# Moving a scale-row accumulation from the second stream's start into the context stream

**Trace summary.** One profiled execution on the slowest core, in us unless ns is written; L12 is line 12 of the kernel. 1 busy time (PEld: TensorE's weight loads), 2 busy tenths in 40 slices (PEclk: granted clock), 3 DMA queues, 4 the chain that ended last, 5 costly groups with the idle time before them and its releaser, 6 DMA issues.

```text
span 2539.3 us, 30959 instructions
## 1 busy us (share of the span) xinstructions
PE 2508.7 (99%) x11974; PEld 2047.7 (81%) x11974; DVE 1946.3 (77%) x2685; ACT 1273.2 (50%) x1754; POOL 98.8 (4%) x143
## 2 busy tenths in 40 slices
PE   8999999999999999999999999999999999999998
PEld 6778777888888888888888888778888888888887
DVE  6776776887776777566978768998985887998866
ACT  6544544545553444455456644436565454455654
POOL 0000000000000000000200000200000000200000
PEclk9999999999999999999999999999999999999999
DMA  9887798566556666676555568654446879544454
GB/s 351 307 308 261 252 317 279 196 215 216 194 182 239 234 241 242 234 258 230 182 164 165 171 244 290 236 166 150 157 145 245 292 257 348 198 147 153 149 190 174
DMA packets 350594, 570.15 MB, mean 225 GB/s; under 512 B 18224, under 2 KB 202800, under 8 KB 346608
## 3 DMA queue, kind: packets, MB, share of 16 engines
q1 hardware_dynamic: 343216, 532.84, 61.2%
q0 software_dynamic: 6512, 34.59, 3.8%
q10 hardware_dynamic: 720, 0.75, 0.1%
HBM read 559.69 MB, written 8.41 MB: 224 GB/s over the span
## 4 chain that ended last, share of the span: by engine, by line
PE 91%; DVE 3%; DMA 3%; ACT 1%; issue 1%; POOL 0%; SPq 0%; DVEq 0%; ACTq 0%
PE acc L587 27%; PE acc L589 27%; PE acc L588 27%; PE aux L1236 2%; PE aux L1261 1%; DVE w_lo L575 1%; DVE rows_u L2142 1%; PE aux L1018 1%; PE aux L1385 1%; DMA xr_s<-x_mid 1%; DMA xr_s<-c_mid 1%; PE aux L1246 1%; DMA rows_in<-in_w_mod 1%; PE aux L880 1%; ACT w_hi L567 0%
## 5 line engine op out<-in xcount | busy, mean ns | idle before, releaser
L575 DVE TENSOR_TENSOR w_lo<-raw,w_hi 128x1024 fp32r<-128x1024 f32 x808 | 990.6, 1229 | 446.5 <-ACT w_hi L567 444.5
L567 ACT ACTIVATE w_hi<-raw 128x1024 fp32r<-128x1024 f32 x808 | 847.1, 1059 | 870.2 <-PE acc L589 806.2
L587 PE MATMUL acc<-w_hi,h_hi 128*128 128x512 f32 x2240 | 893.1, 399 | 15.6 <-DVE w_lo L575 15.6
L589 PE MATMUL acc<-w_hi,h_lo 128*128 128x512 f32 x2240 | 875.4, 391 | 0.0
L588 PE MATMUL acc<-w_lo,h_hi 128*128 128x512 f32 x2240 | 874.3, 390 | 0.0
L587 PEld LDWEIGHTS acc<-w_hi,h_hi 128*128 128x128 f32 x2240 | 422.1, 188 | 120.9 <-issue 26.6
L589 PEld LDWEIGHTS acc<-w_hi,h_lo 128*128 128x128 f32 x2240 | 421.6, 188 | 90.1
L588 PEld LDWEIGHTS acc<-w_lo,h_hi 128*128 128x128 f32 x2240 | 422.5, 189 | 83.7
L587 PE MATMUL acc<-w_hi,u_hi 128*128 128x512 f32 x800 | 318.8, 398 | 1.5 <-DVE w_lo L575 1.4
L589 PE MATMUL acc<-w_hi,u_lo 128*128 128x512 f32 x800 | 312.1, 390 | 0.0
L588 PE MATMUL acc<-w_lo,u_hi 128*128 128x512 f32 x800 | 311.8, 390 | 0.0
(11 more groups left out here) (356 smaller groups left out, 2016.8 us busy)
## 6 DMA issues: line engine op xcount, KB each, us to landing
raw<-in_w_in SPq DMA_DIRECT2D x631, 512.0 KB, 4.7
raw<-in_w_mod SPq DMA_DIRECT2D x112, 512.0 KB, 6.2
raw<-in_w_out SPq DMA_DIRECT2D x96, 512.0 KB, 4.7
rows_in<-in_w_mod SPq DMA_DIRECT2D x80, 512.0 KB, 6.7
raw<-in_w_rnn_out SPq DMA_DIRECT2D x32, 512.0 KB, 4.6
raw<-in_w_o SPq DMA_DIRECT2D x32, 512.0 KB, 5.7
raw<-in_w_attn_out SPq DMA_DIRECT2D x16, 512.0 KB, 5.7
xr_s<-x_mid POOLq DMA_DIRECT2D x4, 1024.0 KB, 13.7
```

The costliest lines, as they stand in the source:

```text
L567: act.activation(w_hi[:, n % NSPLIT], raw[:, slot, (n % 2) * SK:(n % 2) * SK + SK], ACT.Copy).then_inc(hi_ready, 1)
L575: dve.tensor_tensor(w_lo[:, n % NSPLIT], raw[:, slot, (n % 2) * SK:(n % 2) * SK + SK], w_hi[:, n % NSPLIT].bitcast(F32), ALU.subtract).the ...
L587: pe.matmul(acc[pair][m][:, :], a_hi[:, k0 + k, tok], w_hi[:, s, k], start=b, stop=False)
L589: last = pe.matmul(acc[pair][m][:, :], a_lo[:, k0 + k, tok], w_hi[:, s, k], start=False, stop=e)
```

**Old kernel.**

| | before |
|---|---|
| time, median of 3 runs | 2542.69 us (2540.52 to 2544.24) |
| the profiled execution's own time | 2541.07 us |
| its span | 2539.3 us |
| TensorE busy | 2508.7 us, 99% |
| VectorE busy | 1946.3 us, 77% |
| ScalarE busy | 1273.2 us, 50% |
| GpSimd busy | 98.8 us, 4% |
| TensorE waiting for VectorE's `w_lo` after 1100 us | 10.2 us in 5 waits, the longest 4.7 us |
| mean granted TensorE clock | 0.997 |

**Reference program.**

```python
for l in range(DEPTH_2):
    last = l == DEPTH_2 - 1
    ...
    shift, scale, gate = jnp.split((s_lat @ w_mod[l] + b_mod[l])[:, None, :], 3, axis=-1)
    shift_c, scale_c, gate_c = jnp.split(s_ctx @ w_mod[l] + b_mod[l], 3, axis=-1)
    hx = _rmsnorm(x, norm_g[l]) * (1.0 + scale) + shift
    hc = _rmsnorm(ctx, norm_g[l]) * (1.0 + scale_c) + shift_c
    q, k, v, g_att, u_pool, g_pool, a_conv, b_conv, g_conv = jnp.split(hx @ w_in[l], SPLITS, axis=-1)
    ...
    if not last:
        y_c = _mix(_heads_qk(q_c), k_c, v_c, g_att_c, u_pool_c, g_pool_c,
                   a_conv_c, b_conv_c, g_conv_c, lam, lam_init, *lw)
        ctx = ctx + gate_c * y_c
    x = x + gate * y
```

**Change tried.** Half 5 moves from x0's granules 5 to 31 to c0's granules 18 to 94. Half 6 moves from c1 to x0's granules 7 to 24. Half 7 moves from x1's granules 6 to 25 to the places in c1 and at the start of x1 that half 6 had. Buffers, row loads and waits follow; the sum of half 5 is taken in c0's tail, and TensorE's loop over the tail now has the visits for it.

```diff
-CALM += [X0 + n for n in sorted(spans((5, 9), (11, 18), (20, 31), (21, 21), (23, 23), (27, 31)))]
+CALM += [S4 + n for n in (18, 20, 21, 22, 23, 24, 26, 28, 30, 32, 34, 36, 38, 40, 41, 43, 45, 46, 53, 55, 60, 61, 62, 69, 71, 76, 77, 78, 85, 87, 92, 94)]
+CALM += [X0 + n for n in (7, 8, 9, 11, 12, 13, 14, 15, 16, 17, 18, 20, 21, 22, 23, 24)]
 CALM += [C1 + n for n in (4, 5, 7, 8, 10, 11, 13, 14, 17, 18, 20, 21, 29, 30)] + [X1, X1 + 1]
-CALM += [X1 + n for n in (6, 8, 11, 12, 13, 14, 15, 16, 17, 18, 20, 21, 22, 23, 24, 25)]
...
-    Half(1, 1, 1, 2, (0, 1) * 4, X0),
-    Half(1, 2, 0, 1, (0, 1, 0, 1, 0, 2, 2, 2), C1),
-    Half(1, 2, 1, 1, (0, 1) * 4, X1),
+    Half(1, 1, 1, 2, (0, 1, 0, 1, 2, 3, 4, 3), S4),
+    Half(1, 2, 0, 1, (0, 1) * 4, X0),
+    Half(1, 2, 1, 1, (0, 1, 0, 1, 0, 3, 3, 3), C1),
 ]
...
-SUMS += [("half", h, AT[h][-1] + 2) for h in range(3, 8)]
+SUMS += [("half", 3, AT[3][-1] + 2), ("half", 4, AT[4][-1] + 2), ("half", 5, TAIL_SG[0] + 13)]
+SUMS += [("half", h, AT[h][-1] + 2) for h in (6, 7)]
...
             elif h == 5:
+                sp.wait_ge(y_dve, NCH + 1)
+            elif h == 6:
                 sp.wait_ge(split_used, X0 - 3)
-            elif h == 6:
+            elif h == 7:
 
                 sp.wait_ge(split_used, TAIL_SG[1] + 14)
-            elif h == 7:
-                sp.wait_ge(split_used, X1)
...
                     elif h == 5:
+                        dve.wait_ge(x1_out, 32)
+                    elif h == 6:
                         dve.wait_ge(split_used, X0)
-                    elif h == 6:
+                    elif h == 7:
                         dve.wait_ge(*ST[1].at("res", 2 * NCH * NT))
-                    elif h == 7:
-                        dve.wait_ge(split_used, X1)
```

More of the change, by code:

```diff
@@ L184 @@
         if x.slots:
-            clear = AT[h][2 * x.values * (max(t - 2, 6 * (h == 6 and t == 7)) + 1) - 1] if t >= 2 else {0: 12, 1: AT[0][-1], 5: X0 - 2, 6: C1 - 8, 7: X1 + 3}[h]
+            clear = AT[h][2 * x.values * (max(t - 2, 6 * (h == 7 and t == 7)) + 1) - 1] if t >= 2 else {0: 12, 1: AT[0][-1], 5: S4 + 9, 6: X0 - 2, 7: C1 - 8}[h]
             start = min(max(first - 6, clear + 6), first)
@@ L203, in own_queue @@
 def own_queue(item):
-    return min(own_slot(item), 1)
+    return own_slot(item) % 2
 def own_before(item):
@@ L305, in build_program @@
         modchunk = at("modchunk", o3 + 28 * KB, [P, CH])
+        modchunk2 = at("modchunk2", rt + 36 * KB, [P, CH])
         modcol = [at(f"modcol{l}", a, [P, 2 * KT, 2]) for l, a in enumerate((c0 + 7808, o3 + 30 * KB))]
@@ L332, in build_program @@
         bns = at("bns", cm + 4352, [P, NT, 6])
-        gaterows = [at(f"gaterows{i}", a, [P, CH]) for i, a in enumerate((regO + 6 * KB, regH + 12 * KB, regH + 14 * KB))]
+        gaterows = [at(f"gaterows{i}", a, [P, CH]) for i, a in enumerate((regO + 6 * KB, regU + 28 * KB, regH + 14 * KB))]
         rows_u = [at(f"rows_u{v}", regU + 12 * KB + 16 * KB * v, [P, HALF]) for v in range(2)]
@@ L336, in build_program @@
         rows_x = [at(f"rows_x{v}", rt + (4 + 4 * v) * KB, [P, HALF]) for v in range(2)]
-        rows_h = at("rows_h", regH + 28 * KB, [P, HALF])
-        rows = [rows_u, rows_u, rows_u, rows_x, rows_m, rows_u, rows_x[:1], [rows_h]]
+        rows = [rows_u, rows_u, rows_u, rows_x, rows_m, rows_u, rows_u[:1], rows_x[:1]]
         ones = small[:, 40:41]
-        slots_p1, slots_x0, slots_c1, slots_x1 = [
-            [[at(f"rows_in{i}{a}{j}", off, [P, 2, CH]) for j, off in enumerate(pair)] for a, pair in enumerate(pairs_at)]
+        slots_p1, slots_c0, slots_x0, slots_c1 = [
+            [[at(f"rows_in{i}{a}{j}", off, [P, 2, CH]) for j, off in enumerate(pair or ())] for a, pair in enumerate(pairs_at)]
             for i, pairs_at in enumerate((
                 ((regO + 2 * KB, regO + 10 * KB), (regU + 8 * KB, regU + 24 * KB)),
+                ((regO, regO + 4 * KB), (regO + 8 * KB, regO + 12 * KB), (regU, regU + 16 * KB), (regU + 4 * KB, regU + 20 * KB),
+                 (rt + 4 * KB, rt + 93 * KB // 2)),
                 ((rt + 33 * KB // 2, rt + 41 * KB // 2), (regU + 16 * KB, regU + 20 * KB)),
-                ((regO + 8 * KB, regO + 12 * KB), (regO, regO + 4 * KB), (rt + 46 * KB, rt + 50 * KB)),
-                ((regH, regH + 4 * KB), (regH + 16 * KB, regH + 20 * KB))))]
-        own = [slots_p1, slots_p1, None, None, None, slots_x0, slots_c1, slots_x1]
+                ((regO + 8 * KB, regO + 12 * KB), (regO, regO + 4 * KB), None, (rt + 46 * KB, rt + 50 * KB))))]
+        own = [slots_p1, slots_p1, None, None, None, slots_c0, slots_x0, slots_c1]
         kc = at("kc", regO, [P, H2, T])
@@ L514, in load_own @@
             _, h, i = item
-            if h == 6 and i == 5:
+            if h == 7 and i == 5:
                 sp.wait_ge(*ST[1].at("sink", 32))
+            elif h == 5 and i in (4, 5):
+                sp.wait_ge(x1_out, 32)
+            elif h == 5 and i == 6:
+                sp.wait_ge(*ST[0].at("gpT_ps", 1))
+                sp.wait_ge(*ST[0].at("win", 12))
             if own_before(item) is not None:
@@ L593, in products, with chunk_of @@
                 last.then_inc(first_tile, 1)
+        def chunk_of(e):
+            return modchunk2 if SUMS[e][:2] == ("half", 5) else modchunk
         Q1, Q2 = 0, S2
@@ L759, in windows @@
                 if s == 3:
-                    pool.wait_ge(mod_rows, OPS_BEFORE[7])
+                    pool.wait_ge(mod_rows, OPS_BEFORE[8])
                 pool.memset(upad[:, :, 0:PADW], 0.0).then_inc(S["pads"], 1)
@@ L767, in windows @@
                 pool.dma_start(wpl[:, :, :], t["w_pool_2"][l].rearrange("g c d -> c g d")).then_inc(S["pool_in"], 16)
[L768 to L772, removed]
+                if s:
+                    i = s // 3
+                    gate_bias(1, 1 + i, [HALF * i, HALF * i + CH], 1)
                 pool.wait_ge(*S.at("up_r", 2))
@@ L820, in ends @@
                 pool.wait_ge(*S.at("pw_ps", 1))
+                if s == 0:
+                    pool.wait_ge(mod_rows, OPS_BEFORE[6])
                 src = t["ctx_2"][0] if s == 0 else x_mid
@@ L856, in _ @@
             windows(1)
+            gate_rows(1, 1, [0, CH], 1)
             pairs(1)
@@ L1023, in mod_half @@
                 sums_free(e)
+                if h == 5:
+                    pe.wait_ge(*ST[0].at("o_sb", H2))
                 pe.wait_ge(mod_rows, OPS_BEFORE[h + 1])
@@ L1035, in mod_columns @@
                 for c in range(4):
-                    last = pe.transpose(X[3][:, c * P:(c + 1) * P], modchunk[:, c * P:(c + 1) * P], ident[:, :])
+                    last = pe.transpose(X[3][:, c * P:(c + 1) * P], chunk_of(e)[:, c * P:(c + 1) * P], ident[:, :])
                 last.then_inc(mod_cols, 1)
@@ L1303, in iteration @@
                                 pe.wait_ge(*S.at("up_r", 2))
[L1305 to L1308, removed]
+                                if s:
+                                    pe.wait_ge(mod_chunk, len(SUMS) - (s == 1))
                                 for g in range(4):
@@ L1345, in stream @@
                 for n in range(TAIL - (LAST if s == 3 else 0)):
+                    mod_visit(q + n)
                     if n == 3:
@@ L1390, in stream @@
                     b = n - NORM_TAIL[1]
+                    if s == 0 and b == 0:
+                        pe.wait_ge(mod_read, LAYER_COLUMNS[1])
                     if s < 2 and 0 <= b < 8:
@@ L1682, in context_keys @@
                         if c == 0:
-                            act.wait_ge(mod_rows, rows_after(6, 3))
+                            act.wait_ge(mod_rows, rows_after(7, 3))
                         for j in range(2):
@@ L1688, in context_keys @@
                         act.wait_ge(split_used, STR_SG[s] + 24)
-                        act.wait_ge(mod_rows, rows_after(6, 4))
+                        act.wait_ge(mod_rows, rows_after(7, 4))
                         act.activation(vc[:, 1, 0:CH], acc[0][1][:, :], ACT.Copy).then_inc(S["ev_act"], 1)
@@ L1705, in qkT_copy @@
                         act.wait_ge(*S.at("sc_ps", 2 * p))
+                        if s == 0 and p == 0 and h == 0:
+                            act.wait_ge(mod_rows, rows_after(5, 3))
                         act.activation(qkT2[:, h, 0:T], X[h][:, 0:T], ACT.Copy).then_inc(S["qkT_sb"], 1)
@@ L1738, in o_high @@
                     act.wait_ge(*S.at("oT_ps", p + 1))
+                    if s == 0 and p in (0, 2):
+                        act.wait_ge(mod_rows, rows_after(5, 4) if p == 0 else OPS_BEFORE[6])
                     act.activation(b_hi[:, ds(2 * p, 2), :], pair_of(X[2], 0), ACT.Copy).then_inc(S["o_hi"], 1)
@@ L1782, in stream @@
                         if s == 3:
-                            act.wait_ge(mod_sums, 7)
+                            act.wait_ge(mod_sums, 8)
                         act.activation(stg2[:, 0], pair[1][0][:, :], ACT.Sigmoid)
@@ L1886, in stream @@
                         act.wait_ge(*S.at("yc", 2))
+                        if s == 0:
```

(8 more changed lines are left out.)

**Effect.** The edit hardly moved the run time (-0.31%).

| | before | after |
|---|---|---|
| time, median (8 runs each, same chips) | 2542.6 us (2540.52 to 2549.4) | 2535.74 us (2533.41 to 2539.15) |
| ratio after/before, 95% interval | | 0.9969 (0.996 to 0.9978) |
| the profiled execution's own time | 2541.07 us | 2537.98 us |
| its span | 2539.3 us | 2536.2 us |
| VectorE busy | 1946.3 us | 1947.4 us |

The account below looks back on a forecast made before the run. TensorE was taken to bound the kernel nearly everywhere, except the start of x0, where VectorE is full. 13 us gained less 6 lost gives 7 us, so 2535.5 us, range 2529 to 2541.5 us.

Parts of the forecast that it names:

- x0 wins back about 13 us, partly waiting and partly the lower clock: Start of x0: with 16 of half 5's 32 operations' places left filled, it runs like c0, regaining about 13 us.
- Room in c0's granules 18 to 24: c0's granules 18 to 24 have room for added operations: VectorE is busy 12.03 of 25 us.
- TensorE falls about 3 us behind by c0's granule 35, since the margin was under 2 us: c0's granule 35: five added operations of 1.28 us, about 2 us absorbed, margin under 2 us; TensorE some 3 us behind.
- 5 to 6 us in all before granule 56: c0: seven more operations up to granule 46 bring TensorE's total loss to 5 to 6 us before granule 56.
- How the time after granule 37 is lost: c0 after granule 35: seven more operations follow up to granule 46, within 5 to 6 us lost before granule 56.
- its account of how the kernel might end slower: c0's stall grows, softmax steps late, low clock longer: costs 16 us against 13, 2546 us; slower by over 0.2%: chance 0.06.
- With a lowered clock inside that: c0: the 5 to 6 us lost before granule 56 include a lowered TensorE clock; no separate size given.
- Halves 6 and 7 only change places where TensorE never waited: Moving halves 6 and 7 touches only places where TensorE never waited; no gain or loss was counted for it.

**Why the prediction was right, and where a step missed.**

In what follows, c0 and x0 are the context and the token stream of layer 1. A granule is a piece of weights that ScalarE and VectorE split into two parts (VectorE's is `w_lo`) and on which TensorE then does 12 matmuls; four granules are buffered.

The main cause of the measured gain: twelve row operations of half 5 (sums over rows of `w_mod` on VectorE, 128 x 1024 each) stood after granules 25 to 31 of x0, where VectorE also had convolution taps and was slowed by GpSimd's pooling windows. Together they used up VectorE's lead over TensorE. With those twelve alone cut short in the kernel before, and all else kept, TensorE's way from x0's granule 20 to 37 fell from 62.95 to 49.26 us, and the kernel took 2529.11 us (ratio 0.9936). With GpSimd's windows alone cut short it fell to 53.26 us. The taps' share was not tried. The change moves the twelve out and gets 13.03 us there; it pays 6.96 us between c0's granule 20 and x0's granule 20, and 1.65 us come back behind. That is 7.72 us, against 7.9 by the measured ratio.

- *x0 wins back about 13 us, partly waiting and partly the lower clock.* Right: 13.03 us. TensorE's waits in x0 from 1600 to 1700 us fell from 8.9 to 0.4 us; the other 4.5 us are about what 41.1 busy us at a granted clock of 0.89 to 0.90 lose against full clock (an estimate from these rows: 4.3 us). The prediction argued from matmul counts in two windows and from c0 as the model of an undisturbed stream. It took the 16 operations that stay ahead of the taps to be harmless, which held, but it spoke of all 32 of half 5 as the relief; the stall belonged to the late twelve only. With 18 of the 20 early ones cut short in the kernel before, the time did not move (ratio 0.9995, 0.9986 to 1.0005), because VectorE cannot save up more than four granules of lead, and with them it was 0.1 us from that.
- *Room in c0's granules 18 to 24.* Right: TensorE stays busy for all of the 25 us there, and VectorE's busy time rises from 12.03 to 16.42 us.
- *TensorE falls about 3 us behind by c0's granule 35, since the margin was under 2 us.* Right: 3.06 us up to granule 37. With the twelve operations of granules 26 to 46 cut short in the changed kernel this was 0.03 us, and with GpSimd's windows cut short in their place, 0.00 us. The terms inside were off, though, and nearly cancelled: the five operations took 7.4 us and not 6.4 (the last two 1.79 and 1.75 us, beside GpSimd), about 4.0 us of them were absorbed and not 2, and the margin was 1.0 us.
- *5 to 6 us in all before granule 56.* Somewhat too much: 4.4 us up to the scores of granule 47. The rest of c0's price lies elsewhere: 1.20 us are a sum over partitions that only changed place, 0.40 us are two later groups of scores that came 0.20 us later each (both stayed with those twelve operations cut), and about 0.9 us are one slower DMA landing ahead of x0. The total, 6.96 us, is near the predicted 6 partly for these other reasons.
- *How the time after granule 37 is lost.* Missed in kind: not a wait for `w_lo`, but first attention scores that came 1.3 us late behind a GpSimd copy, which waited for a late write of VectorE. With only the seven row operations of granules 36 to 46 cut short this delay was gone. The prediction had such lateness only in its account of how the kernel might end slower.
- *With a lowered clock inside that.* This term failed. The granted clock stayed at 1.00 in c0. In x0 before, VectorE kept TensorE waiting up to 4.7 us at a time, and the clock fell; in c0 after, no wait was over 1.2 us. Windows of 5 us about the longest waits, in the kernel before (x0) and then after (c0):

```profile
1640.00:1645.00 5.00, 1.09 (x5) 0.56 (x3) 4.96 (x4) 1.06 (x1) 4.76 (x4) 0.96 0.25 85
1645.00:1650.00 5.00, 4.24 (x10) 3.41 (x11) 4.96 (x5) 0.00 (x0) 4.76 (x4) 0.50 0.00 0
```

```profile
1240.00:1245.00 5.00, 3.50 (x14) 2.19 (x13) 4.96 (x6) 2.06 (x2) 2.99 (x2) 1.00 0.39 132
1245.00:1250.00 5.00, 4.71 (x19) 3.60 (x20) 4.93 (x9) 1.12 (x2) 0.00 (x0) 1.00 0.66 210
```

  Each row has the window, then its length, TensorE's busy time, and near the end its granted clock: behind the wait that leaves 1.09 us busy of 5 the clock is 0.50, the lower of its two levels (1.2 of 2.4 GHz); beside the wait of 1.16 us in c0 it stays at 1.00.
- *Halves 6 and 7 only change places where TensorE never waited.* Right as far as the traces show: with half 6 in it, x0 takes 49.92 us from granule 20 to 37, and what follows is 1.65 us shorter, mostly one sum, worth 1.20 us in c0, that has left x1. No run moved them alone.

The predicted 2535.5 us met the measured 2535.74 closer than its terms deserve, and that is partly luck: x0's gain was right to 0.1 us, but the price was made up of other parts than forecast, and the kernel before itself ran at 2540.52 to 2549.4 us. Why the two later groups of scores lose 0.20 us each was not tried. Nor is the slower landing shown to belong to the change: the stretch that holds it took 136.23 us after the change, but 134.95 to 135.55 us in the three shortened versions of the changed kernel, as in four traces with the code of before there (134.93 to 135.59).

**What to carry to other kernels.**

Side work on an engine that feeds the critical one is free as long as the feeder's lead, here four buffered granules, is not used up, and room further ahead cannot be saved beyond that bound. So place it by the local margin: find the granule where the feeder finishes closest ahead of its consumer, and count every load that stands shortly before it, a neighbour's slowing included. A late write on the feeder can also hold up work that does not pass through these buffers, as the first scores showed. And when two loads together overflow a margin, taking away either shows most of the stall (13.69 and 9.69 us in x0), so such gains are not to be added.

**What the runs showed of the hardware.**

- GpSimd's twelve window operations cost VectorE more than their small busy share suggests. With them cut to 8 columns in x0 they still took 3.2 to 4.0 us for each group of four, yet a `w_lo` beside them took 1.22 us and not 1.74; TensorE's way from granule 20 to 37 was 9.69 us shorter.
- The same number of idle microseconds can cost differently through the clock: with 9.0 us idle in x0's two windows the clock was 0.95 and 0.77 and x0 took 64.12 us; with 8.9 us idle it was 0.89 and 0.90, and 62.95 us.
- Waits of one length did not always cost clock. Near 775 us, in block one, TensorE waits 2.4 to 2.5 us for VectorE in all eight traces. In three of them the clock then fell (0.66 to 0.70 in one window of 5 us, with matmuls 0.43 us apart in place of 0.23 in the changed kernel's), in five it stayed at 1.00. The waits of up to 1.2 us in c0 left it at 1.00.
- The kernel before took 2541.15 us at a mean granted clock of 0.998 and 2549.33 us at 0.995. Most of that spread goes with the clock: 0.003 of some 2545 us are 7.6 us (an estimate); no trace shows where in those runs the clock was lost.
- The way from the start to c0's granule 20, nearly all of it in code that no version changed, took 1195.4 to 1200.0 us in eight traces. A difference of two spans under 5 us says little in this kernel, and marks inside the traces say more.
